# Moving the adaLN shift of three sub-layers from the input of the projections to a bias at their output

### Which function is being tuned?

```python
def _modulate(h, shift, scale):
    return h * (1.0 + scale[:, None, :]) + shift[:, None, :]

def _conv_mixers(h, w_in, sc_w, cf_b_in, cf_dw_w, cf_dw_b, cf_ln_g, cf_ln_b, w_out, b_out):
    u = h @ w_in
    gate_b = u[..., :SC_WIDTH]
    gate_c = u[..., SC_WIDTH:2 * SC_WIDTH]
    xa = u[..., 2 * SC_WIDTH:3 * SC_WIDTH]
    ub = u[..., 3 * SC_WIDTH:] + cf_b_in
    ya = gate_b * _depthwise_conv(gate_c * xa, sc_w)
    z = ub[..., :CF_WIDTH] * jax.nn.sigmoid(ub[..., CF_WIDTH:])
...
def _swiglu(h, wg, wu, wd):
    return (jax.nn.silu(h @ wg) * (h @ wu)) @ wd
...
        mp = _adaln(c_ctx[None, :].astype(xp.dtype), ada_w[l], ada_b[l])
        ms = _adaln(c, ada_w[l], ada_b[l])
        hp = _modulate(_rmsnorm(xp, norm_pre[l, 0]), mp[:, 0], mp[:, 1])
        hs = _modulate(_rmsnorm(xs, norm_pre[l, 0]), ms[:, 0], ms[:, 1])
...
        fp = _modulate(_rmsnorm(xp, norm_pre[l, 1]), mp[:, 3], mp[:, 4])
        fs = _modulate(_rmsnorm(xs, norm_pre[l, 1]), ms[:, 3], ms[:, 4])
```

### Which lines change?

The multiply by scale and reciprocal norm writes `HB` in bf16 directly, and the second pass is gone for the convolution input and for both feed-forwards. The input of the attention projections keeps it. The shift is sent through the weights instead: the shift vectors (latent and context, two columns) are multiplied by the same weights, and the result is a bias per output row. For the convolutions this is a product of its own of two columns for each weight tile, ahead of its first step. For the feed-forward the rows of `HB` are two columns longer (1282); for hidden chunks 0 and 1 the product of the two columns is made on its own, for the others it comes out of the matmul of the context block (258 columns instead of 256), which now goes first in each hidden chunk. Silu, sigmoid and the evictions of the convolution's gate take the bias as their operand, and products on VectorE become scalar_tensor_tensor. At the start only the four scale chunks of the modulation weights are multiplied ahead of step 0; the four shift chunks are multiplied after the second of its four weight tiles. The load of the second block of x waits for the first of them.

```diff
+ADA_SCALE = (4, 5, 6, 7)
+ADA_FIRST = ADA_SCALE + (0, 1, 2, 3)
...
+    HBW = 1282
+    HB2 = sb("HB2", [128, 2, 8, HBW], BF16, at=P0)
...
+    def unshifted(no):
+        return jobs[no][2] in ((0, 0), (0, 1), (1, 1),)
...  TensorE, feed-forward
+                if gi == 0:
+                    pe.wait_ge(*shf.at(l))
+                    b = ring.take(("fb", l), fbd, (l, "first"))
...
+                    for hc in range(SKEW):
+                        s = (wi + hc) % 3
+                        pe.wait_ge(*wgu_ld[s].at((l, gi, hc)))
+                        for half in range(2):
+                            for kc in range(8):
+                                i = pe.matmul(ps[b][:, 4 * hc + 2 * half:4 * hc + 2 * half + 2], wgu[s][:, kc, half * 128:(half + 1) * 128],
+                                              HB[0][:, kc, 1280:1282], start=(kc == 0), stop=(kc == 7))
+                    i.then_inc(*gum.inc(("fb", l)))
                 for hc, (gt, lt, n, v) in ffn_order(gi, blocks):
...
-                        pe.wait_ge(*nh.at((h_key(l, 1, gt), 7)))
+                        pe.wait_ge(*nt.at((h_key(l, 1, gt), 7)))
+                    m = n + 2 if gi == 0 and hc >= SKEW and v else n
...
-                            i = pe.matmul(ps[b][:, :n], wgu[s][:, kc, half * 128:(half + 1) * 128],
-                                          HB[gi][:, kc, lt:lt + n], start=(kc == 0), stop=(kc == 7))
+                            i = pe.matmul(ps[b][:, :m], wgu[s][:, kc, half * 128:(half + 1) * 128],
+                                          HB[gi][:, kc, lt:lt + m], start=(kc == 0), stop=(kc == 7))
...  TensorE, start
-        for i_, ng in enumerate(ADA_FIRST):
+        for ng in ADA_SCALE:
             for _ in ada(0, ng):
                 pass
-            if i_ == 5:
-                for c in range(0, 8, 2):
-                    sums(0, 1, c)
+        for c in range(0, 8, 2):
+            sums(0, 1, c)
+
+        def glu_bias(ci):
...
+            for half in range(2):
+                for kc in range(8):
+                    i = pe.matmul(ps[b][:, 2 * half:2 * half + 2], cw1[ci][:, kc, half * 128:(half + 1) * 128], shc[:, kc, :],
+                                  start=(kc == 0), stop=(kc == 7))
...
+        def conv3_bias(ci):
...
+            for j3 in range(3):
+                for kc in range(8):
+                    i = pe.matmul(ps[b][:, 2 * j3:2 * j3 + 2], cw2[ci][:, kc, j3 * 128:(j3 + 1) * 128], shc[:, kc, :],
+                                  start=(kc == 0), stop=(kc == 7))
...
-                                pe.wait_ge(*(nhd if kc % 2 else nh).at((key, kc)))
+                                pe.wait_ge(*nt.at((key, kc)))
...
-                    if k + 1 < CONV_STEPS and (ci, half) in ((0, 1), (1, 0)):
-                        for c in (4, 6) if ci else (0, 2):
+                    if (k, ci, half) == (0, 1, 1):
+                        for ng in ADA_FIRST[4:]:
+                            for _ in ada(0, ng):
+                                pass
+                        glu_bias(0)
+                        glu_bias(1)
+                    if k + 1 < CONV_STEPS and (ci, half) in (((0, 1), (1, 0)) if k else ((3, 0), (3, 1))):
+                        for c in (4, 6) if (half == 0) == (k > 0) else (0, 2):
                             sums(k + 1, 1, c)
...  ScalarE
-            for c in range(8):
+            for c in range(0 if unshifted(no) else 8):
                 yield from k.till("mod", c)
                 modulate(no, c)
...
+                    if gi == 0 and hc >= SKEW and v:
+                        act.activation(fbias[:, hc, 0, :], p[:, n:n + 2], AF.Copy).then_inc(*fba.inc((l, hc)))
+                    act.wait_ge(*(fba.at((l, hc)) if hc >= SKEW else fbd.at((l, "first"))))
+                    act.activation(tmpf[len(t_hist) % 4][:, :n], p[:, :n], AF.Silu, bias=fbias[:, hc, 0, v:v + 1], scale=1.0
                                    ).then_inc(*silu.inc((l, hc, gt)))
...
         for k in range(CONV_STEPS):
             more = k + 1 < CONV_STEPS
+            if k == 0:
+                for ci in range(4):
+                    gate(ci, 0)
+                    if ci == 1:
+                        squares_in(1)
+                rstd(1, 1)
+                continue
...
                 rstd(k + 1, 1)
-                modulate(k + 1, 0)
             gate(1, k)
             gate(2, k)
-            for c in (2, 4, 6) if more else ():
-                modulate(k + 1, c)
             gate(3, k)
...  VectorE
+            if unshifted(no):
...
+                dve.scalar_tensor_tensor(h_out(no, c), x, A_(l, s, c, v), r, ALU.mult, ALU.mult).then_inc(*nt.inc((key, c)))
+                return
...
-                    dve.tensor_tensor(actb[:, hc, lt:lt + n], ps[ffn_bank(l, gi).of[("u", l, hc, gt)]][:, :n], tmpf[t_i % 4][:, :n], ALU.mult
-                                      ).then_inc(*hid.inc((l, hc, gt)))
+                    dve.scalar_tensor_tensor(actb[:, hc, lt:lt + n], p[:, :n], fbias[:, hc, 1, v:v + 1], tmpf[t_i % 4][:, :n],
+                                             ALU.add, ALU.mult).then_inc(*hid.inc((l, hc, gt)))
...
+            if k == 0:
+                for ci in range(4):
+                    if ci >= 2:
+                        glu_bias(ci)
+                    gated(ci, 0)
+                for c in range(8):
+                    pre(1, c)
+                continue
...  GpSimd: order of the weight loads
-        for ng in ADA_FIRST:
+        for ng in ADA_SCALE:
             ada0(ng)
-        for ci in range(4):
+        for ci in range(2):
+            pool.dma_start(out=cw1[ci][:], in_=cw1_d[ci]).then_inc(*cw1_ld[ci].inc(0, 16))
+        for ng in ADA_FIRST[4:]:
+            ada0(ng)
+        for ci in range(2, 4):
             pool.dma_start(out=cw1[ci][:], in_=cw1_d[ci]).then_inc(*cw1_ld[ci].inc(0, 16))
```

More of the change, by code:

```diff
@@ L85, in ffn_order, with last_of @@
 def ffn_order(gi, blocks):
-    first = [(hc, b) for b in blocks for hc in range(SKEW)] if gi == 0 else []
-    return first + [(hc, b) for hc in range(SKEW if gi == 0 else 0, NHC) for b in blocks]
+    if gi:
+        return [(hc, b) for hc in range(NHC) for b in blocks]
+    return [(hc, b) for b in blocks for hc in range(SKEW)] + [(hc, b) for hc in range(SKEW, NHC) for b in (blocks[2], blocks[0], blocks[1])]
+def last_of(gi, hc, blocks):
+    return blocks[1 if gi == 0 and hc >= SKEW else -1][0]
 ATT_BLOCKS = [(gt, gi, lt, n, v) for gi, g in enumerate(FFN_GROUPS) for (gt, lt, n, v) in g]
@@ L332, in build_pass @@
     ntmp = [sb("ntmp%d" % i, [128, 512], F32) for i in range(4)]
+    fbias = sb("fbias", [128, NHC, 2, 2], F32, at=NT0 + 6144)
     NSW0 = off[0]
@@ L369, in build_pass @@
             for g in range(16)]
+    bcv = sb("bcv", [128, 20, 2], F32, at=o + 4 * 2304 + 2752)
+    shc = sb("shc", [128, 8, 2], BF16, at=o + 4 * 2304 + 2912)
     o = X0
@@ L389, in build_pass @@
     QM = HB
-    o += 2 * 20480
+    o += 2 * 16 * HBW
     QG = [sb("QG%d" % i, [128, 4, 1280], BF16, at=o + i * 10240) for i in range(2)]
@@ L508, in build_pass @@
     pad0 = sig("pads_cleared")
+    shc_ok = sig("conv_shift_written")
+    cbm = sig("conv_bias_summed")
+    cbv = sig("conv_bias_written")
     cin = sig("conv_projected")
@@ L531, in build_pass @@
     hid = sig("hidden_written")
+    shf = sig("shift_columns_written")
+    fba = sig("gate_bias_written")
+    fbd = sig("up_bias_written")
     dnm = sig("down_summed")
@@ L593, in h_in @@
     def h_in(no, c):
[L595 to L598, removed]
+        n = jobs[no][3][3]
+        return ntmp[c % 3][:, :n]
     def z_lat(g, d=0):
@@ L765, in ffn @@
                 ring = ffn_bank(l, gi)
+                if gi == 0:
+                    pe.wait_ge(*shf.at(l))
+                    b = ring.take(("fb", l), fbd, (l, "first"))
+                    for u in ring.free:
+                        pe.wait_ge(*u[0].at(u[1]))
+                    for hc in range(SKEW):
[6 more added lines that the diff above has]
+                    i.then_inc(*gum.inc(("fb", l)))
                 for hc, (gt, lt, n, v) in ffn_order(gi, blocks):
@@ L808, in pe_prog @@
         pe.wait_ge(*const_ok.at("all"))
-        for i_, ng in enumerate(ADA_FIRST):
+        for ng in ADA_SCALE:
             for _ in ada(0, ng):
                 pass
-            if i_ == 5:
-                for c in range(0, 8, 2):
-                    sums(0, 1, c)
+        for c in range(0, 8, 2):
+            sums(0, 1, c)
+        def glu_bias(ci):
+            b = ba.take(("cb", ci), cbv, ci)
+            for u in ba.free:
+                pe.wait_ge(*u[0].at(u[1]))
+            pe.wait_ge(*shc_ok.at(0))
+            for half in range(2):
+                for kc in range(8):
+                    i = pe.matmul(ps[b][:, 2 * half:2 * half + 2], cw1[ci][:, kc, half * 128:(half + 1) * 128], shc[:, kc, :],
+                                  start=(kc == 0), stop=(kc == 7))
+            i.then_inc(*cbm.inc(ci))
+        def conv3_bias(ci):
```

(55 more changed lines are left out.)

33 lines of the change are left out of this document (18 added, 15 removed).

### What did one profiled run look like?

How to read it: one execution, slowest core, us unless ns; L and a number is a source line. 1 busy time by engine, 2 the same in 40 slices (tenths; PEclk the granted TensorE clock), 3 DMA queues, 4 the chain that set the end, 5 groups by cost and what they waited for, 6 DMA issues and landing times.

```text
span 2567.3 us, 38740 instructions; the slowest of 8 cores (2551.9 to 2567.3 us)
## 1 busy us (share of the span) xinstructions
PE 2355.7 (92%) x12912; PEld 1181.2 (46%) x13144; DVE 1125.8 (44%) x1664; ACT 1322.7 (52%) x1820; POOL 180.9 (7%) x258
## 2 busy tenths in 40 slices
PE   2889997899999999888799999999898999999997
PEld 1355543455555554544333333333344455555544
DVE  3623645732005412667255676666555621034213
ACT  2633446531125524557699999999755511133122
POOL 1000000000000000234200000000000000000000
PEclk8999999999999999999899999999999999999999
DMA  9372453774236751731321000001225733436522
GB/s 201 97 133 45 113 115 107 181 158 79 43 60 129 162 108 53 172 76 44 68 50 34 1 1 1 1 1 34 54 94 157 185 62 59 80 85 165 118 46 99
DMA packets 105356, 222.83 MB, mean 87 GB/s; under 512 B 15824, under 2 KB 38704, under 8 KB 104784
## 3 DMA queue, kind: packets, MB, share of 16 engines
q0 software_dynamic: 28640, 109.77, 24.8%
q1 hardware_dynamic: 76528, 110.58, 13.3%
HBM read 278.07 MB, written 43.06 MB: 125 GB/s over the span
## 4 chain that ended last, share of the span: by engine, by line
PE 79%; ACT 6%; DVE 6%; issue 5%; DMA 3%; SPq 0%; POOL 0%; ACTq 0%; DVEq 0%; POOLq 0%
PE psum L776 28%; PE psum L1091 10%; PE psum L1109 9%; PE psum L797 7%; PE psum L748 7%; PE psum L730 4%; PE psum L689 3%; PE psum L843 2%; PE psum L1033 1%; DVE ntmp L1911 1%; PE psum L854 1%; PE psum L885 1%; DMA xblk<-x 1%; DMA awb<-ada_w 1%; ACT nsqA L1156 1%
## 5 line engine op out<-in xcount | busy, mean ns | idle before, releaser
L776 PE MATMUL psum<-HB,wgu 128*128 128x512 bf16 (+1 forms) x4144 | 769.8, 344 | 4.4 <-issue 0.2
L1483 ACT ACTIVATE pT<-psum 128x1024 bf16<-128x1024 f32 (+1 forms) x608 | 561.8, 999 | 47.8 <-PE psum L1091 42.6
L776 PEld LDWEIGHTS psum<-HB,wgu 128*128 128x128 bf16 x4224 | 413.5, 98 | 349.1 <-issue 6.0
L1597 DVE TENSOR_TENSOR actb<-psum,tmpf 128x512 bf16<-128x512 f32 (+1 forms) x264 | 159.0, 602 | 676.7 <-PE psum L776 598.7
L1247 ACT ACTIVATE tmpf<-psum 128x512 f32<-128x512 f32 (+1 forms) x264 | 137.0, 522 | 410.6 <-PE psum L776 410.3
L1911 DVE RECIPROCAL ntmp<-psum 64x512 f32<-64x512 f32 x80 | 268.4, 3355 | 153.0 <-PE psum L1109 138.4
L748 PE MATMUL psum<-actb,wdb 128*128 128x512 bf16 (+1 forms) x1041 | 194.3, 343 | 0.8
L797 PE MATMUL psum<-actb,wdb 128*128 128x512 bf16 (+1 forms) x1040 | 189.9, 343 | 1.5 <-DVE actb L1597 0.7
L1109 PE MATMUL psum<-pT,VG 128*128 128x512 bf16 (+1 forms) x601 | 177.6, 376 | 4.8 <-DVE QG L1922 4.3
L1091 PE MATMUL psum<-HB,KM 96*128 96x512 bf16 (+1 forms) x608 | 176.9, 372 | 3.9 <-issue 1.7
L1091 PE MATMUL psum<-QG,KG 128*128 128x512 bf16 (+1 forms) x588 | 174.7, 376 | 5.9 <-ACT pT L1483 2.6
(11 more groups left out here) (244 smaller groups left out, 2259.5 us busy)
## 6 DMA issues: line engine op xcount, KB each, us to landing
wgu<-wgu POOLq DMA_DIRECT2D x88, 512.0 KB, 6.3
x_scr<-xblk SPq DMA_DIRECT2D x12, 2048.0 KB, 8.0
xblk<-x_scr SPq DMA_DIRECT2D x12, 2048.0 KB, 11.9
wdb<-wdn POOLq DMA_DIRECT2D x32, 704.0 KB, 8.8
xblk<-x SPq DMA_DIRECT2D x9, 2048.0 KB, 13.4
awby<-ada_w POOLq DMA_DIRECT2D x16, 512.0 KB, 5.1
y<-xblk SPq DMA_DIRECT2D x4, 2048.0 KB, 9.2
awb<-ada_w POOLq DMA_DIRECT2D x13, 512.0 KB, 22.6
```

The costliest lines, as they stand in the source:

```text
L776: i = pe.matmul(ps[b][:, :n], wgu[s][:, kc, half * 128:(half + 1) * 128], HB[gi][:, kc, lt:lt + n], start=(kc == 0), stop=(kc == 7))
L1483: act.activation(pT[u % 4][:, :, :n], psum[:, b:b + 2, :n], AF.Exp, scale=0.125 if HEADS[j][0] == "g" else 96.0 ** -0.5).then_inc(*pe_x.in ...
L1597: dve.tensor_tensor(actb[:, hc, lt:lt + n], ps[ffn_bank(l, gi).of[("u", l, hc, gt)]][:, :n], tmpf[t_i % 4][:, :n], ALU.mult).then_inc(*hid ...
```

### How fast was the old version?

| what | before |
|---|---|
| time, median of 3 runs | 2571.72 us (2570.1 to 2576.29) |
| profiled execution, its own time | 2568.98 us |
| its span (slowest core) | 2567.3 us (cores 2551.9 to 2567.3) |
| TensorE matmul busy | 2355.7 us, 92% |
| VectorE busy | 1125.8 us, 44% |
| ScalarE busy | 1322.7 us, 52% |
| mean granted clock of TensorE, by core | 0.976 to 0.984 |

### Did it help?

The kernel needs nearly the same time, 0.46% less.

| | before | after |
|---|---|---|
| time, median of 5 runs | 2574.58 us | 2561.6 us |
| ratio, after to before, 95% interval | | 0.9954 (0.9939 to 0.997) |
| span of the profiled run, slowest core | 2567.3 us | 2559.0 us |
| its cores | 2551.9 to 2567.3 us | 2554.0 to 2559.0 us |

The kernel is 0.46% faster.

What follows compares the result with a forecast made beforehand. Limits: TensorE waiting for modulated input in gated linear unit steps 0 to 4, ScalarE's queue in output projections, TensorE alone in the feed-forward. Terms -8 - 7 + 5 = -10 us gave 2562 us, range 2552 to 2573.

Steps and rivals of the forecast that it cites:

- Steps 2 to 4: Gated linear unit: without shifts the chain from norm sums takes 10.9 us instead of 13.46 us, 8 us saved in all.
- Start and step 1: Gated linear unit: first matmuls about 4 us sooner, but second block of x requested later, so step 1 gains 0.
- Output projections: Both layers: half of 13.6 us of TensorE waits for squares goes in each, less other waits; 7 us saved.
- What is added: TensorE: ten two-column groups for convolutions, four for feed-forwards, at most 0.54 us per 16 matmuls, and further columns; 5 us added.
- TensorE alone is the limit inside the feed-forward: Feed-forward: the prediction named TensorE as the only limit there; no separate size given.
- the biases stay off the path: Biases on silu and products were claimed to stay off the path, with no time booked for them.
- the rival of the forecast: Late second x block and 1282-column HB rows delay step 1 by 8 us; projections give nothing; 2580 us; slower 0.11.

### Why the time came out near the forecast, and where the sum behind it was wrong

The main cause of the gain is that the pass that added the shift is gone from between VectorE and TensorE in the five steps of the gated linear unit, the first stage, in which each step multiplies one block of tokens while the norm of the next is made. With the convolution part of the change alone the kernel took 2558.93 us, a ratio of 0.9955, the same as the 0.9954 of the whole change; with the feed-forward part alone the ratio was 0.9997 (0.9986 to 1.0008). With the shift of the convolution input dropped and the start left in its old order the stage took 92.2 us instead of 111.3 us (102.0 us in the kernel after) and the kernel 0.9912 of its time. So it is the pass that went, and not the new order of the start (the scale chunks first, the shift chunks inside step 0).

The forecast took 10 us off the 2571.72 us that were known then (median of 3) and came to 2562 us. Measured were 2574.58 us before (median of 5) and 2561.6 us after, and by the ratio the gain is 12 us. Its total was near, its terms were not:

- **Steps 2 to 4, forecast 8 us.** The forecast priced the chain from the end of the norm sums to the last chunk of the modulated input at 10.9 us instead of 13.46 us, 2.6 us a step. The chain took 10.3 us. The term was too small: in the profiled slowest cores, from the norm sums of step 1 (82.6 and 81.6 us) to the last matmul of the stage (156.9 and 140.8 us), 15 us went. TensorE's timeline before, at the starts of step 2, of step 3 and of the context step:

```profile
97.95 0.82 PE L829 MATMUL psum<-HB,cw 128*128 128x512 bf16 x2 [1.30 <-ACT HB L1175]
99.86 2.54 PE L829 MATMUL psum<-HB,cw 128*128 128x512 bf16 x10 [1.10 <-ACT HB L1175]
...
117.55 0.82 PE L829 MATMUL psum<-HB,cw 128*128 128x512 bf16 x2 [1.30 <-ACT HB L1175]
119.57 3.92 PE L829 MATMUL psum<-HB,cw 128*128 128x512 bf16 x10 [1.20 <-ACT HB L1175]
...
138.64 0.27 PE L829 MATMUL psum<-HB,cw 128*128 128x256 bf16 x1 [1.72 <-ACT HB L1175]
```

  The busy times and clock of core 2 before, then of core 0 after, by step:

```profile
79.00:99.80 20.80, 17.47 (x71) 7.24 (x72) 12.85 (x19) 13.04 (x17) 0.00 (x0) 0.93 0.46 126
99.80:119.50 19.70, 16.24 (x70) 6.95 (x72) 12.85 (x19) 12.96 (x17) 0.00 (x0) 1.00 0.49 134
119.50:140.50 21.00, 17.09 (x71) 7.29 (x72) 12.78 (x19) 12.98 (x17) 3.71 (x7) 0.91 0.87 155
140.50:157.00 16.50, 16.38 (x122) 13.17 (x122) 3.35 (x5) 2.54 (x4) 1.06 (x2) 0.81 1.03 193
```

```profile
95.50:111.60 16.10, 15.63 (x70) 6.98 (x72) 10.81 (x16) 10.38 (x14) 0.00 (x0) 1.00 0.57 163
111.60:127.00 15.40, 14.92 (x70) 6.87 (x71) 10.12 (x14) 9.35 (x11) 3.71 (x7) 1.00 0.84 136
127.00:141.00 14.00, 13.55 (x122) 11.73 (x122) 3.48 (x5) 2.06 (x3) 1.06 (x2) 1.00 1.05 201
```

  The columns are the stretch, its length, busy time and instructions of PE, PEld, DVE, ACT and POOL, then the granted clock as a share of 2.4 GHz, the busy share and GB/s of the DMA engines. A step at the full clock took 19.7 us before and 16.1 us after: 3.6 us where the forecast had 2.6 us, some 3 us more over three steps. The rest, 4 to 5 us, is TensorE's clock, which the forecast left out. Two of the three steps before, and the closing matmuls of the context step, ran at a mean clock of 0.93, 0.91 and 0.81, that is with a part at the 1.2 GHz level, after idle times of 1 to 2 us ahead of matmuls. In step 3 ten matmuls took 3.92 us, where ten took 2.54 us in step 2, and the closing matmuls of the context step took 16.59 us before and 13.37 us after. With idle times of 0.3 to 0.4 us the clock stayed at 1.00. It is so in all eight cores: from 136 to 156 us the clock was 0.83 to 0.91 before, from 127 to 140 us it was 1.00 after. The Trainium skill, TensorE: Matmul & The Clock Gate, "What's actually happening", says that the gate follows how busy the engine has been; the rows agree in that the clock fell only with the longer idle times, but the step from 99.80 to 119.50 us had idle times of 1.3 and 1.1 us as well and stayed at 1.00.

- **Start and step 1, forecast 0.** The forecast had step 0 about 4 us sooner and step 1 no sooner, because the second block of x is requested later. The kernel enters step 0 some 6.5 us sooner. The second block of x was requested at 50.9 us and not near 55 us, its norm sums ended at 69.99 us, and the first matmul of step 1 ran at 73.90 us after an idle time of 3.9 us, but the first 16 took 7.84 us: the first eight started 0.66 us apart, as fast as VectorE wrote the chunks of the modulated input, the next ones 0.43 us apart, and the clock over these 7.7 us was 0.56. The norm sums inside step 1 came at 81.58 us, before at 82.63 us (80.5 and 80.6 us as medians over the cores). That term was right to about 1 us. The new start bought nothing: with the shift dropped and the start left in its old order these sums came at 78.5 us, 2 us sooner, though that kernel also makes no bias products.

- **The wait for DMA, not in the forecast.** At the medians over the cores the stage ended 16.0 us sooner (139.8 instead of 155.8 us), and the three-way projections started only 9.2 us sooner (150.3 instead of 159.5 us). TensorE waits there for the rows of the fourth block, which DMA rewrites into the layout of the convolutions. They share the DMA engines with weight loads that are issued as the steps end. The DMA page of the kernel after, 115 to 150 us (queue, packets, MB, share of the 16 engines; issues with median time to landing):

```profile
q0 software_dynamic: 1243, 5.54, 91.5%
q1 hardware_dynamic: 1163, 1.05, 11.1%
...
awb<-ada_w POOLq DMA_DIRECT2D x2, 512.0 KB, 26.9
zl<-zc SPq DMA_DIRECT2D x6, 128.0 KB, 17.5
```

  The weights (q0) take nine tenths of the engines' time, and a store of 128 KB takes 17.5 us, where it took 9.8 us in a stretch without weight loads (80 to 100 us, before). The same loads were there before: from 115 to 150 us the weights took

```profile
q0 software_dynamic: 1029, 4.34, 73.2%
...
zl<-zc SPq DMA_DIRECT2D x8, 128.0 KB, 15.4
```

  What changed is how much time is left for the last store. In the slowest core it was issued 13.7 us sooner (130.25 instead of 143.94 us) but took 20.7 us instead of 16.0 us, so it landed 9.0 us sooner (150.9 instead of 160.0 us), while the stage ended 16 us sooner. With the smaller loads it took 12.2 us. With an eighth of the bytes in five of those loads the projections followed 3.8 us behind the stage (medians over the cores) instead of 10.9 us, and the ratio to the kernel before fell to 0.9929 (0.9913 to 0.9945). So 7 us of the gain of the steps were lost behind a store that shares the engines with weight loads, and smaller loads give them back. The Trainium skill, DMA: Bandwidth & Descriptors, "Issuing engines are not separate DMA queues", says that transfers issued by different engines run on the same 16 DMA engines and interleave, and the trace agrees.

- **Output projections, forecast 7 us.** They got 8.1 and 4.6 us shorter (medians over the cores), 12.7 us. The mechanism was the one named, shifts in ScalarE's queue ahead of the squares of the norm: with the shifts dropped and nothing added they got 9.6 and 5.2 us shorter. The size rests on a misread sum. The forecast took 13.6 us of waits for squares as those of one output projection and half of it for each of two layers, less what other waits take back. But these were counted from 370 to 506 us, and the projection ends at 443.5 us. From 370 to 443 us stand only 7.4 us, in the slowest core before:

```profile
PE psum L689 <- ACT nsqA L1156: 6.7, 9, 2.2
PE psum L689 <- ACT nsqB L1156: 0.7, 1, 0.7
```

  The other 6.2 us stood in the feed-forward, where the waits for squares did not shrink. What the sum left out are TensorE's waits for the reciprocal norm itself and, again, the clock. All waits of TensorE in the projections went from 14.1 to 8.7 us and from 16.9 to 11.9 us (medians over the cores), and in layer 0 the mean clock over the projection was 0.95 before and 0.98 after, with 89.35 and 86.09 us of busy time (slowest cores).

- **What is added, forecast 5 us.** The convolutions got 3.1 us longer, near the price of their products of two columns. The feed-forwards got 5.9 and 7.4 us longer, where the forecast had four groups of matmuls at up to 0.54 us, 2.2 us for both, and held that TensorE alone is the limit inside the feed-forward. It was not: 7.8 us of waits for squares stood in the first one before, up to its first down product, and 13.1 us after. Further matmuls are the small part: the first products of two columns took 0.94 us for 32, the others two columns more in 258. The larger part is the order of the blocks, which the forecast passed over: with the context block first and nothing else changed, in the kernel before, the same two stretches got 4.1 and 4.4 us longer. The norms of the output projection are still being finished in the feed-forward, one step for each stretch of blocks; TensorE meets the sums of a norm in its own queue and stands there until ScalarE has squared. In the kernel after one such wait reads

```profile
465.57 0.59 PE L707 MATMUL psum<-nsqB,ones_b 128*128 128x512 bf16 x2 [2.48 <-ACT nsqB L1219]
466.00 3.15 PE L808 MATMUL psum<-HB,wgu 128*128 128x258 bf16 x16
```

  and in 216 us of the slowest core they add up to 12.8 us in 10 waits, against 7.9 us in 5 before. The remaining 1.8 and 3.0 us are the further matmuls and the biases together, and no run parts them. The waits of TensorE point to the biases: as medians over the cores they are 11.1 and 12.1 us with the order alone and 13.1 and 14.1 us in the kernel after, 2.0 us more in each. The biases stand in the queue of ScalarE, ahead of squares: silu on 512 columns went from 593 to 687 ns, and a copy of two columns for each hidden chunk was added (167 ns). So the forecast that the biases stay off the path is doubtful. In the end the two halves of the feed-forward part cancel: 0.9997.

- **The slowest core.** The terms above are medians over cores. They sum to some 5 us, and 3.4 us of it are left at the last down product (2543.4 to 2540.0 us); 1.4 us went in the second group of feed-forward 0 (201.5 instead of 200.1 us up to its down products), which also has the longer silu. The metric is the slowest core, and it gained more: the median over runs of the slowest core's span fell from 2569.9 us (12 runs, made with the experiments) to 2559.7 us (4 runs), that of the median core from 2560.1 to 2555.9 us. The cores lie closer together after the change. In the profiled runs the last matmul of the gated linear unit started within 3.9 us over the cores before and within 5.1 us after, the output projection within 11.0 us (333.2 to 344.2 us) before and within 6.0 us (329.2 to 335.2 us) after. So the spread did not shrink in the steps, but behind them, in the wait for the rows and in the convolutions. What made it smaller stays open. The forecast compared single rows with a total of the slowest core and did not see this; without it 10 us would have been too much. The agreement of 2562 with 2561.6 us is in good part luck: 15 us instead of 8 us in the steps, 7 us lost at a wait that the sum did not have, 12.7 us instead of 7 us in the projections and 16 us instead of 5 us for what is added happen to cancel, and the spread of the cores does the rest.

### What carries over to other kernels?

Price a pass that stands between two engines from the stage where the later engine waits for it, and look at the engine's clock as well: 3.6 us a step at the full clock became 15 us over three steps here. Before booking such a gain at the end, look at what the next stage waits for; here its data came through DMA engines that prefetches kept nine tenths busy, 7 us of 16 us turned into a wait, and smaller prefetches gave them back. When work is reordered in a stage whose queues also carry another stage's work (here the squares and sums of the norms), check how that work falls on the short pieces: moving one block of 256 columns cost 4 us in each feed-forward, nearly as much as the removal of the shifts had saved in the output projection of layer 1 (4.6 us).

### What was not expected of the hardware?

Idle times of 1 to 2 us ahead of a few matmuls went with a lower granted clock over the step: 0.93 and 0.91 in two of three steps, and 0.81 in the 16.5 us after; with 0.3 to 0.4 us of idle time in the same places it was 1.00. What decides in which of the steps the clock falls was not tried. Where TensorE had idled 3.9 us and then got its input chunk by chunk, the clock over the next 7.7 us was 0.56, and the next 16 matmuls of 512 columns took 7.84 us, against 3.62 us for 16 later in the same kernel; the waits for the chunks are part of that.

A store of 128 KB between two places in SBUF took 9.8 us (median) with no weight loads beside it and 17.5 us with weight loads at nine tenths of the DMA engines' time.

Rows of 1282 bf16 in the modulated input, instead of 1280, did not slow the matmuls that read them: the mean matmul of 512 columns in the feed-forward took 378 ns, against 381 ns before. So the rival of the forecast that had the longer rows slow the reads and the time at 2580 us did not come about.
